# First group of a state-space mixer written out by itself, with two z tiles formed in parts around the transposes of x

**Profile.** How to read it: one execution, slowest core, us unless ns; L and a number is a source line. 1 busy time by engine, 2 the same in 40 slices (tenths; PEclk the granted TensorE clock), 3 DMA queues, 4 the chain that set the end, 5 groups by cost and what they waited for, 6 DMA issues and landing times.

```text
span 1079.2 us, 14989 instructions
## 1 busy us (share of the span) xinstructions
PE 1026.2 (95%) x4950; PEld 816.2 (76%) x4950; DVE 894.5 (83%) x956; ACT 619.2 (57%) x603; POOL 464.2 (43%) x298
## 2 busy tenths in 40 slices
PE   0998999999999998998999999999999999999997
PEld 0776787788778776764588888888888888888883
DVE  6486877878877788984599989999999999998986
ACT  0374553464355246340477767777777777777761
POOL 1542554554455355124232452335332542345467
PEclk9899999999999999998999999999999999999999
DMA  9536237225423825777499999999999999999991
GB/s 361 153 98 213 61 111 241 67 69 185 145 78 89 280 62 217 272 289 264 169 342 374 380 381 367 375 388 376 363 369 376 390 375 360 377 381 380 360 351 79
DMA packets 100595, 285.17 MB, mean 264 GB/s; under 512 B 9939, under 2 KB 51083, under 8 KB 83286
## 3 DMA queue, kind: packets, MB, share of 16 engines
q1 hardware_dynamic: 93888, 272.72, 69.1%
q0 software_dynamic: 4208, 7.66, 2.0%
q10 hardware_dynamic: 2470, 4.41, 1.2%
HBM read 276.60 MB, written 15.73 MB: 271 GB/s over the span
## 4 chain that ended last, share of the span: by engine, by line
PE 81%; DVE 6%; DMA 4%; issue 3%; ACT 3%; POOL 1%; SPq 1%; DVEq 0%; ACTq 0%; POOLq 0%
PE ps L1954 15%; PE ps L1956 15%; PE ps L1958 15%; PE ps L1622 5%; PE ps L1624 5%; PE ps L1623 5%; PE ps L1975 2%; DMA both<-in_x 2%; DMA ssd<-in_ada_w 2%; PE ps L1904 1%; PE ps L1906 1%; PE ps L1905 1%; PE ps L1947 1%; PE ps L1938 1%; PE ps L1691 1%
## 5 line engine op out<-in xcount | busy, mean ns | idle before, releaser
L1347 DVE TENSOR_TENSOR moe_r<-moe,moe_r 128x2048 fp32r<-128x2048 f32 x180 | 412.2, 2310 | 58.5 <-ACT moe_r L924 56.7
L924 ACT ACTIVATE moe_r<-moe 128x2048 fp32r<-128x2048 f32 x180 | 344.7, 1927 | 122.8 <-PE ps L1958 117.8
L1954 PE MATMUL ps<-moe_r 128*128 128x512 f32 x720 | 210.6, 397 | 0.2 <-DVE moe_r L1347 0.2
L1956 PE MATMUL ps<-moe_r 128*128 128x512 f32 x720 | 205.3, 389 | 0.0
L1958 PE MATMUL ps<-moe_r 128*128 128x512 f32 x720 | 205.3, 389 | 0.0
L573 POOL TENSOR_TENSOR ssd_r<-ssd,ssd_r 128x1024 fp32r<-128x1024 f32 x50 | 122.5, 2450 | 148.3 <-ACT ssd_r L719 143.7
L1956 PEld LDWEIGHTS ps<-moe_r 128*128 128x128 f32 x720 | 135.1, 188 | 28.6
L1958 PEld LDWEIGHTS ps<-moe_r 128*128 128x128 f32 x720 | 135.1, 188 | 28.5
L1954 PEld LDWEIGHTS ps<-moe_r 128*128 128x128 f32 x720 | 131.9, 188 | 26.5 <-DVE moe_r L1347 0.9
L647 POOL DMA_INDIRECT ydram<-moe,moe_i x14 | 31.2, 2227 | 224.1 <-DVE moe L1465 224.1
L1622 PE MATMUL ps<-ssd_r 128*128 128x512 f32 x312 | 125.2, 401 | 0.0
(11 more groups left out here) (312 smaller groups left out, 1490.9 us busy)
## 6 DMA issues: line engine op xcount, KB each, us to landing
moe<-in_moe_w_up SPq DMA_DIRECT2D x116, 1024.0 KB, 7.2
moe<-in_moe_w_down SPq DMA_DIRECT2D x64, 1024.0 KB, 8.4
ssd<-in_ssd_w_in SPq DMA_DIRECT2D x36, 512.0 KB, 3.9
ssd<-in_ada_w SPq DMA_DIRECT2D x30, 512.0 KB, 4.9
raw<-in_moe_w_up SPq DMA_DIRECT2D x12, 1024.0 KB, 8.4
ssd<-in_ssd_w_out SPq DMA_DIRECT2D x16, 512.0 KB, 4.8
ssd<-in_ada_w SPq DMA_DIRECT2D x4, 1024.0 KB, 11.9
ydram<-both ACTq DMA_DIRECT2D x2, 2048.0 KB, 9.5
```

What stands on the lines that cost most here:

```text
L924: act.activation(wr[:, part_slot(i), 0, :], ring[i % RING], ACT.Identity).then_inc(s_wh, 1)
L1347: dve.tensor_tensor(wr[:, part_slot(i), 1, :], ring[i % RING], wr[:, part_slot(i), 0, :].bitcast(F32), ALU.subtract).then_inc(s_wl, 1)
L1954: mm(to[i], xh, wh[i], start=start, stop=False)
L1956: mm(to[i], xh, wl[i], start=False, stop=False)
```

**Starting point.**

- time, median of 3 runs: 1079.93 us (1077.73 to 1083.06)
- the profiled execution's own time: 1080.94 us
- its span: 1079.2 us
- TensorE (PE) busy: 1026.2 us, 95%
- VectorE (DVE) busy: 894.5 us, 83%
- ScalarE (ACT) busy: 619.2 us, 57%
- GpSimd (POOL) busy: 464.2 us, 43%
- mean granted clock of TensorE: 0.989

**Computes.**

```python
z, xbc, dt = split(h @ w_in, [2048, 2048 + 3072])       # h: 512 x 1024
xbc = silu(causal_depthwise_conv(xbc, conv_w, conv_b))  # 4 taps
xs, bm, cm = split(xbc, ...)                            # 4 groups of 8 heads of 64; state 128
dt = softplus(dt + dt_bias); a = -exp(a_log)
y = ssd_chunked_scan(xs, dt, a, bm, cm) + d_skip * xs   # decay = exp(segment sums of dt * a)
y = rms_norm(y * silu(z)) * norm_g                      # by group
x = layer_norm(alpha * x + (1 + g1) * (y @ w_out))
# then router, two experts of 16 per token, and a second layer_norm
```

**Change tried.** The first group is taken out of the loop and written out. In it the transposes of x go to banks 6, 7, 1 and 6 instead of 0, 6, 7 and 1. Its first z tile is formed in two parts: five of its eight chunks before the turn, three ahead of the fourth transpose of x. Its second z tile has four chunks after the first state sum and four after the second. The sixth projected tile comes directly behind the fifth, ahead of the decay sums and their transposes, and VectorE convolves it before it copies them. On ScalarE the second high part of z goes from the start of each turn to the end of the turn before, and for the first group to the place between the activations of tiles 3 and 5. The sum of each tile is taken over the same products in the same order.

```diff
@@ -303,14 +303,16 @@
         wo_bank = lambda i: (0, 1, 4)[i % 3]
         out_bank = lambda t: (6, 7, 2, 3)[t]
         turn_bank = lambda h: 6 + h % 2
-        x_banks = (0, 6, 7, 1)
+        x_turn_bank = lambda g, k: (6, 7, 1, 6)[k] if isinstance(g, int) and g == 0 else (0, 6, 7, 1)[k]
         row_bank = (2, 4, 6, 0)
         ctx.enter_context(nc.allow_non_contiguous_dma("columns of a few constants"))
         block = ctx.enter_context(nc.Block())

-        def groups(run, body, last):
-
-            with run.Fori(0, G - 1) as g:
+        def groups(run, body, last, alone=0):
+
+            for g in range(alone):
+                body(g)
+            with run.Fori(alone, G - 1) as g:
                 body(g)
             last(G - 1)

@@ -773,7 +775,6 @@
                 act.activation(ysplit[:, 0, q, :], yT[:, q, :], ACT.Identity, scale=gnd[:, 0, q:q + 1]).then_inc(s_yh, 1)

             def turn(g, last):
-                turn_unit(g, 1)
                 act.wait_ge(s_btr, g + 1)
                 act.activation(btok, bank4(5), ACT.Identity).then_inc(s_btok, 1)
                 act.wait_ge(s_yl, 4 * g + 1)
@@ -838,6 +839,7 @@
                     turn_unit(g, 12)
                     turn_unit(g, 13)
                     turn_unit(g + 1, 0)
+                    turn_unit(g + 1, 1)

             act.wait_ge(s_dtp, 1)
             act.activation(dtv[0][0:32], ps[0:32, 3, :], ACT.Identity, bias=dtb[0:32]).then_inc(s_prea, 1)
@@ -870,6 +872,9 @@
             conv0(0, 4)
             turn_unit(0, 0)
             silu(0, 3)
+            act.wait_ge(ld_u[1], 32)
+            act.wait_ge(s_unit, 5)
+            act.activation(wsplit[:, 1, 0, :], stage[:, 1, :], ACT.Identity).then_inc(s_uh, 1)
             conv0(0, 5)
             silu(0, 4)
             silu(0, 5)
@@ -1204,7 +1209,7 @@
                 dve.tensor_tensor(cbm, bank4(4), causal.unsqueeze(1).broadcast_to([P, TT, P]), ALU.mult).then_inc(s_cbm, 1)
                 for k in range(TT):
                     dve.wait_ge(s_xtr, TT * g + k + 1)
-                    src = bank(x_banks[k]).rearrange("p (h n) -> p h n", h=HG)
+                    src = bank(x_turn_bank(g, k)).rearrange("p (h n) -> p h n", h=HG)
                     col = lambda n: gtok[:, k, n, :].unsqueeze(2).broadcast_to([P, HG, HD])
                     dve.tensor_tensor(xdt[:, k, :].rearrange("p (h n) -> p h n", h=HG), src, col(1), ALU.mult).then_inc(s_xdt, 1)
                     if k < 3:
@@ -1320,12 +1325,12 @@
             xbc_tile(0, 2)
             xbc_tile(0, 3)
             xbc_tile(0, 4)
+            xbc_tile(0, 5)
             dve.wait_ge(s_tokp, 2)
             dve.tensor_copy(tok, ps[:, 5, 0:TT * 96].rearrange("p (c s h) -> p c s h", c=TT, s=3)).then_inc(s_tok, 1)
             dve.tensor_copy(elast, ps[:, 4, 0:P].rearrange("p (j n) -> p j n", j=HG)).then_inc(s_tok, 1)
-            xbc_tile(0, 5)
             dve.wait_ge(s_tok, 2)
-            groups(dve, lambda g: turn(g, False), lambda g: turn(g, True))
+            groups(dve, lambda g: turn(g, False), lambda g: turn(g, True), 1)

 
             def scale(t):
@@ -1615,14 +1620,26 @@
                 pe.wait_ge(s_ul, i + 1)
                 products_of([open_part(i, s).rearrange("p (k n) -> p k n", k=DC) for s in range(2)], bank(x_tile_bank(0, i)))

-            def products_of(w, to):
+            def products_of(w, to, chunks=range(DC)):

                 wh, wl = w
-                for k in range(DC):
+                for k in chunks:
                     mm(to, wh[:, k, :], hin[:, 0, k, :], start=(k == 0), stop=False)
                     mm(to, wh[:, k, :], hin[:, 1, k, :], start=False, stop=False)
                     op = mm(to, wl[:, k, :], hin[:, 0, k, :], start=False, stop=(k == DC - 1))
-                op.then_inc(s_unit, 1)
+                if chunks[-1] == DC - 1:
+                    op.then_inc(s_unit, 1)
+
+            def first_z(i, chunks):
+
+                if chunks[0] == 0:
+                    if i == 0:
+                        pe.wait_ge(s_cv, 1)
+                    else:
+                        pe.wait_ge(s_xdt, 3)
+                        pe.wait_ge(s_xw, 3)
+                    pe.wait_ge(s_ul, unit_z(0, i) + 1)
+                products_of(parts(i, DC, P), bank(i), chunks)

             def xbc_tile(g, i):
                 if i >= 2:
@@ -1661,7 +1678,7 @@
                     dt_op.then_inc(s_dtp, 1)
                 op = mm(to, wl[:, k, :], hin[:, 0, k, :], start=False, stop=final)
             op.then_inc(s_unit, 1)
-            for i in range(1, NT - 1):
+            for i in range(1, NT):
                 open_tile(i)
             pe.wait_ge(s_prea, 7 + G)
             pe.wait_ge(s_rowc, 4)
@@ -1673,7 +1690,6 @@
             for k in range(TT):
                 op = nc.tensor.transpose(ps[:, 5, k * 96:(k + 1) * 96], stk[0:96, k * P:(k + 1) * P], ident[0:96, 0:96])
             op.then_inc(s_tokp, 1)
-            open_tile(NT - 1)

             def acum_rows(g, h):

@@ -1832,6 +1848,7 @@
                     mm(bank(n), ones, acc[:, n * 512:(n + 1) * 512], start=True, stop=True).then_inc(s_bc, 1)

             def turn(g, last):
+                opening = isinstance(g, int) and g == 0
                 pe.wait_ge(s_silu, NT * g + 2)
                 pe.wait_ge(s_var, g + 1)
                 for k in range(TT):
@@ -1851,14 +1868,23 @@
                     if k == 0:
                         pe.wait_ge(s_cv, NT * g + NT)
                         pe.wait_ge(s_bcu, 2 * g + 1)
+                    if k == 3 and opening:
+                        first_z(0, range(5, DC))
+                        pe.wait_ge(s_xw, 1)
                     for j in range(4):
-                        op = nc.tensor.transpose(ps[:, x_banks[k], j * P:(j + 1) * P], xT[:, j, k * P:(k + 1) * P], ident)
+                        op = nc.tensor.transpose(ps[:, x_turn_bank(g, k), j * P:(j + 1) * P], xT[:, j, k * P:(k + 1) * P], ident)
                     op.then_inc(s_xtr, 1)
                 state_sum(g, 0)
-                z_tile(g, 0)
+                if opening:
+                    first_z(1, range(0, 4))
+                else:
+                    z_tile(g, 0)
                 state_sum(g, 1)
                 acum_rows(g, 2)
-                z_tile(g, 1)
+                if opening:
+                    first_z(1, range(4, DC))
+                else:
+                    z_tile(g, 1)
                 state_sum(g, 2)
                 acum_rows(g, 3)
                 acum_rows(g, 4)
@@ -1910,8 +1936,9 @@
                             gate_products(g)
                     op.then_inc(s_unit, 1)

+            first_z(0, range(0, 5))
             pe.wait_ge(s_tok, 2)
-            groups(pe, lambda g: turn(g, False), lambda g: turn(g, True))
+            groups(pe, lambda g: turn(g, False), lambda g: turn(g, True), 1)

 
             for k in range(3, DC - 1):
```

**After the run.**

| | before | after |
|---|---|---|
| median of the timed runs | 1078.45 us (19 runs, 1076.26 to 1083.06) | 1073.56 us (19 runs, 1070.26 to 1078.4) |
| the profiled execution's span | 1079.2 us | 1072.4 us |
| mean granted clock | 0.989 | 0.994 |

What follows compares the result with a forecast made beforehand. TensorE, busy for 95% of the span, was taken to bound the kernel. Of 11.0 us won, 4 come back: 11.0 - 4 = 7 us, put up to 7.5, for a forecast of 1072.4 us, range 1067.5 to 1078.

Steps and rivals of the forecast that it cites:

- The stops that go: First group's opening, 73 to 107 us: 7.2 us of TensorE idle time and 3.8 us of low clock won, 11.0 together.
- the last stop: TensorE's 0.7 us idle, latest of four in the first group's opening, counted as won but perhaps only partly there.
- What comes back at the third z tile: Near 97 us, TensorE waits for the third z tile's low part: 3 us stop, up to 1 us low clock.
- The gain should reach the end: After the opening: later groups and experts are dense on TensorE, so the gain of 7.5 us should last.
- The rival of the prediction: Rest of first group and end: VectorE's heads and expert weight transfers set the pace, leaving 1080 us; no separate chance.

**Why the prediction held in direction and range, and was 1.2 us off.**

**The main cause.** The change won 9.3 us where it acts, in the opening of the first group, and gave 3.7 us of it back in the third group, in a collision between VectorE and GpSimd. 9.3 - 3.7 = 5.6 us, beside a measured gain of 5.3 us by the ratio of 0.9951 (medians 1078.45 and 1073.56 us). With GpSimd alone held back until VectorE's three small copies were done, the changed kernel took 1071.39 us, 8.9 us below the kernel before that was run beside it (ratio 0.9918, medians 8.0 us apart).

**The stops that go: right but for 0.7 us.** The forecast counted 7.2 us of idle time and 3.8 us of low clock, 11.0 us together. Of these the last stop, 0.7 us, stayed. The other 10.3 us went (1.4 + 2.3 + 2.8 + 3.8): the clock reads 1.00 in both stretches where it was 0.58 and 0.64. The sixth tile ended at 81.2 us and the first two z tiles at 98.9 us, or 79.0 and 96.7 without the late start of 2.2 us, where 79.0 and 97 were forecast. One row was misread: the table load at 89.47 us, called the exponential's, stands at the line of the high part itself, while the exponential's own load is at 87.85 us. Both loads are still there after the change, at 85.72 and 87.34 us, the second now ahead of the next copy on ScalarE.

**What comes back at the third z tile: sized too high.** The step was a new stop of 3 us near 97 us and 1 us of low clock behind it. Measured: one stop of 0.45 us at 100.6 us, with the clock at 1.00 behind it, and about 1 us in all between the state sums and the third z tile. The low part ran from 98.57 to 100.94 us, and meanwhile TensorE had a state sum and two decay sums to form, from 98.90 us on; the tile began at 101.08. Hence 9.3 us in the opening and not 7.

**What each part is worth.** The sixth tile behind the fifth, alone, won 5.4 us in the opening by the trace and 4.0 us in the time (1075.42 us). It left one stop of 3.0 us for VectorE's copy of the decays, and this stop isn't there when the z tiles are divided as well. The 3.9 us between 5.4 and 9.3 are theirs by subtraction; they were not run alone. The early second high part was counted as part of the gain; put back for the first group it changed nothing there (within 0.1 us; 1074.39 us), as even the late low part ended 1.5 us ahead of its use.

**"The gain should reach the end": wrong.** The forecast looked at the order of the work of later groups and at the boundary on ScalarE, where one part moves. It overlooked that writing out a turn on VectorE and TensorE changes VectorE's issue times where the loop turns back, between the second group and the third. In the third group the last of three small copies with which VectorE opens a turn had started 0.86 us after the last accumulation's start, 0.28 us ahead of GpSimd's subtraction of a weight's low part; now it started at 1.24 us, 0.11 us behind GpSimd, and took 2.30 us in place of 0.16 for its four elements a partition. TensorE waited 2.10 us for the scalings behind it and then ran at a granted clock of 0.61 from 279.6 to 284 us, most of it at the lower of its two levels (1.2 in place of 2.4 GHz). It is no chance: three kernels with the written-out turn, in which GpSimd does not wait for the copies, show the 2.30 us copy in the third group in one trace each, one of them the kernel before with only the turn written out, and the two kernels without it (the one before, and the one with only the tile moved) do not. With only the turn written out, the trace loses 3.65 us there, and the kernel took 1081.59 us (ratio 1.0017, interval 0.9999 to 1.0034), so the time alone does not show it slower.

The Trainium skill, page "SBUF — State Buffer", section "Who interferes with whom", says that copies on VectorE can use, in a two-port mode, a port pair shared with GpSimd, and that "Whoever issues first gets the shared pair for the whole instruction; the other fully blocks (not throttle)", while a VectorE instruction with at most one input from SBUF and outside the two-port modes does not contend. The trace agrees: the copy that began 0.11 us behind GpSimd ended at 277.53 us, GpSimd at 277.49, and the copy that was 0.03 us ahead of it took its usual 0.17. In the second group a product of VectorE with one input from PSUM ran beside the subtraction from the same 179.85 us on and took its usual 0.69 us.

**The rival of the prediction did not come.** VectorE's heads did not pace the rest of the first group: the gain stood at 7.1 us (9.3 less the late start) from the 400th to the 1200th product.

**The range.** 1073.56 us lies within 1067.5 to 1078. A gain of 7.5 us was forecast, from 1079.93 us to 1072.4. The opening gave 1.8 us more than that and the third group took 3.7, which leaves 5.6 by the traces (4.9 by the medians); the median of the kernel before is 1.5 us lower in 19 runs than in the first three, so only 1.2 us show in the time. That closeness is partly luck: the extra 1.8 us of the opening and the 1.5 us by which the first three runs of the kernel before lay too high hide most of the 3.7 us that were not foreseen. Most of the chance, 0.74, was put on faster by over 0.5%, and the measured gain is 0.49%: just on the other side of that bound.

**Not settled.** The profiled executions differ by 6.8 us where the times differ by 5.3. Two pieces of that pair are not of the change's making as far as the runs show: x came 2.2 us later, and at the experts' start the low clock cost the kernel before 3.6 us in its one profile. The mean clock of that execution was 0.989. In 24 further runs of the kernel before it was 0.989 to 0.994, with a median of 0.992 and 0.989 in only two, so the traced execution was at the low end; where the clock was low in the others isn't recorded. The 9.3 us rest on the same one trace of the kernel before: with only the turn written out, the opening took 1.6 us less than in it. Nor is it known why VectorE issues its copies 0.3 us later in the third group when the first turn is written out, and not in the second.

**What to carry to other kernels.**

When a part is moved or a turn written out, look beyond it for pairs of VectorE and GpSimd instructions that pass each other by a tenth of a microsecond: a tiny copy ahead of a long GpSimd instruction is an order by luck, and one semaphore makes it an order by right, at no cost that the trace here shows. Compare the start of the same product, by its number, in two traces: gains and losses become steps, and a step outside the changed stretch is where a missing gain went. Count a stop as won only when the work that fills it is ready by then, and drop each part of a change alone before crediting it.

**What the runs showed of the hardware that had not been expected.**

- A copy of 128x4 elements on VectorE takes 0.16 us, and 2.30 us when GpSimd has begun a 128x1024 subtraction 0.1 us before. In the kernel before the third copy started 0.28 us ahead of GpSimd in two groups, and both went at their usual pace. Its opening shows the same collision all the same: the copy below, of 128x32 elements, began 0.71 us behind GpSimd's subtraction of 91.90 us, took 1.69 us where it takes 0.17 in the other groups, and ended at 94.30 us, GpSimd at 94.26. No engine waited for it.

```profile
92.61 1.69 DVE L1213 COPY ssd<-both 128x32 f32 x1
```

- The same 2.10 us wait of TensorE was followed by a clock of 0.61 in one kernel and of 1.00 in another: a cost of 3.7 us against 2.1. The Trainium skill, page "TensorE: Matmul & The Clock Gate", section "What's actually happening", says of the slow products before the clock rises that their number is "run-variable". No two runs of one kernel are traced here; what the traces show is that the fall differed between kernels after the same wait. At the experts' start, too, a wait of 2.6 us was followed by a clock of 1.00 with only the sixth tile moved, and of 0.54 with the high part put back. The windows of the kernel with the high part put back, and of the one with only the turn written out:

```profile
279.00:284.00 5.00, 4.61 (x18) 3.49 (x19) 4.87 (x12) 0.05 (x1) 0.00 (x0) 1.00 0.32 93
```

```profile
287.00:292.00 5.00, 4.42 (x11) 3.15 (x12) 4.87 (x11) 0.00 (x0) 0.00 (x0) 0.66 0.35 98
```
